# A constants' table without its last 32 columns, and the stacked identities computed on the chip

### Which function is being tuned?

```
def moe(h, router_w, router_b, w_gate, w_up, w_down):
    scores = jax.nn.sigmoid((h @ router_w).astype(jnp.float32))
    ...                                   # group-limited top 2 of 16 experts, gates
    hid = jnp.einsum('bld,edf->blef', h, w_gate)
    up = jnp.einsum('bld,edf->blef', h, w_up)
    act = jax.nn.silu(hid) * up * gates[..., None].astype(h.dtype)
    return jnp.einsum('blef,efd->bld', act, w_down)

for l in range(DEPTH):                    # for the context tokens, then for the latent ones
    sh1, sc1, g1, sh2, sc2, g2 = modulation(cond, l)
    h = rmsnorm(x, norm_g[l, 0]) * (1 + sc1) + sh1
    out = ...                             # even_mixer or odd_mixer
    x = x + g1 * out
    h = rmsnorm(x, norm_g[l, 1]) * (1 + sc2) + sh2
    x = x + g2 * moe(h, router_w, router_b, moe_w_gate[l], moe_w_up[l], moe_w_down[l])
```

### Which lines change?

fold4 leaves the table, and so do the 16 columns of zeros behind it: const is 592 columns wide instead of 624. fold4 becomes a buffer of 16 columns of its own, allocated behind gates. VectorE fills it, after it has copied parR, with the sum of the identity's four blocks of columns 0, 32, 64 and 96, each 16 columns wide, in three additions with two drains between them.

```diff
@@ shape_constants
                                    np.tile(np.arange(P, dtype=np.float32) + 1, (P, 1)),
-                                   np.tile(NE - np.arange(NE, dtype=np.float32), (P, 1)),
-                                   np.tile(np.eye(32, NE, dtype=np.float32), (4, 1)),
-                                   np.zeros((P, 16), np.float32)], axis=1)
+                                   np.tile(NE - np.arange(NE, dtype=np.float32), (P, 1))], axis=1)
@@ build
-        const = sb("const", 128 + 64 + 3 * 128 + 2 * NE + 16)
+        const = sb("const", 128 + 64 + 3 * 128 + NE)
...
         rank16 = const[:, 576:576 + NE]
-        fold4 = const[:, 576 + NE:576 + 2 * NE]
         rbias = sb("rbias", NE)[:, :]
...
         gates = sb("gates", TC * NE)[:, :].rearrange("p (c e) -> p c e", c=TC)
+        fold4 = sb("fold4", NE)[:, :]
         ps = ctx.enter_context(nc.psum_tensor("ps", [P, 8, 512], FP))
@@ the vector block
             v.wait_ge(s["par_tr"], 2)
             V.tensor_copy(parH[:, :], ps[:, 7, 0:48])
             V.tensor_copy(parR[:, :], ps[:, 7, 64:168]).then_inc(s["par_ev"], 1)
+            V.tensor_tensor(fold4, ident[:, 0:NE], ident[:, 32:32 + NE], ALU.add)
+            v.drain()
+            V.tensor_tensor(fold4, fold4, ident[:, 64:64 + NE], ALU.add)
+            v.drain()
+            V.tensor_tensor(fold4, fold4, ident[:, 96:96 + NE], ALU.add)
 
             v.wait_ge(s["filt_ld"], 48)
```

### What does the profiler show before the change?

How to read it: one execution, slowest core, us unless ns; L and a number is a source line. 1 busy time by engine, 2 the same in 40 slices (tenths; PEclk the granted TensorE clock), 3 DMA queues, 4 the chain that set the end, 5 groups by cost and what they waited for, 6 DMA issues and landing times.

```text
span 1181.4 us, 14696 instructions
## 1 busy us (share of the span) xinstructions
PE 1036.7 (88%) x5476; PEld 566.5 (48%) x5477; DVE 367.2 (31%) x777; ACT 239.8 (20%) x462; POOL 115.7 (10%) x185
## 2 busy tenths in 40 slices
PE   5998999888997899997789879996968997999793
PEld 1344554444445565653354445553446654655351
DVE  4523300546646310000001474477270000000018
ACT  1320100102504011110001141892141111011012
POOL 5030600030000020000000230000000001000120
PEclk9999999998998899998889889998989999999987
DMA  9989770456746398999999772221094999999993
GB/s 326 408 245 310 217 234 0 161 180 249 282 145 248 130 339 296 398 396 399 397 394 398 285 250 71 72 72 71 1 351 157 373 397 398 394 363 394 395 402 123
DMA packets 118748, 316.57 MB, mean 268 GB/s; under 512 B 8650, under 2 KB 9835, under 8 KB 112477
## 3 DMA queue, kind: packets, MB, share of 16 engines
q1 hardware_dynamic: 105584, 286.34, 65.2%
q0 software_dynamic: 10336, 27.44, 7.4%
q10 hardware_dynamic: 2764, 1.92, 0.6%
HBM read 300.37 MB, written 15.31 MB: 267 GB/s over the span
## 4 chain that ended last, share of the span: by engine, by line
PE 66%; DMA 11%; DVE 7%; ACT 5%; SPq 5%; issue 3%; DVEq 2%; POOL 0%; ACTq 0%; POOLq 0%
PE ps L523 22%; PE ps L771 18%; PE ps L682 7%; PE ps L803 7%; PE ps L752 6%; DMA W<-in_moe_w_up 6%; DMA mods<-in_ada_w 3%; SPq L332 2%; PE ps L553 2%; SPq L337 2%; PE ps L540 2%; DMA W<-y_rows,row_i 1%; DMA y_rows<-hT 1%; ACT hT L1133 1%; SPq L330 1%
## 5 line engine op out<-in xcount | busy, mean ns | idle before, releaser
L523 PE MATMUL ps<-hT,W 128*128 128x384 f32 (+1 forms) x596 | 199.5, 494 | 3.0 <-ACT hT L1133 3.0
L771 PE MATMUL ps<-W,hT 128*64 128x256 f32 x1280 | 150.2, 396 | 18.9 <-DMA W<-in_moe_w_up 17.9
L523 PEld LDWEIGHTS ps<-hT,W 128*128 128x128 f32 x596 | 113.2, 191 | 88.5 <-issue 11.4
L771 PE MATMUL ps<-W,mods 128*64 128x256 f32 x1152 | 134.6, 394 | 19.6 <-DMA W<-in_moe_w_up 15.8
L1627 DVE TENSOR_TENSOR mods<-mods,ps 128x256 f32<-128x256 f32 x38 | 15.5, 420 | 399.7 <-ACT mods L1190 399.7
L803 PE MATMUL ps<-W,mods 128*64 128x512 f32 x608 | 136.3, 593 | 0.0
L771 PEld LDWEIGHTS ps<-W,hT 128*64 128x64 f32 x1280 | 94.9, 143 | 70.5 <-issue 29.7
L771 PEld LDWEIGHTS ps<-W,mods 128*64 128x64 f32 x1152 | 84.9, 142 | 65.6 <-issue 29.0
L682 PE MATMUL ps<-W,hT 128*128 128x512 f32 x192 | 87.2, 612 | 10.7 <-DVE hT L1872 9.6
L803 PEld LDWEIGHTS ps<-W,mods 128*64 128x64 f32 x608 | 43.0, 137 | 75.5 <-issue 72.0
L752 PE MATMUL ps<-E,h 128*128 128x256 f32 x288 | 70.1, 405 | 9.8 <-DVE E L1556 7.4
(11 more groups left out here) (285 smaller groups left out, 946.5 us busy)
## 6 DMA issues: line engine op xcount, KB each, us to landing
W<-in_moe_w_gate SPq DMA_DIRECT2D x32, 2048.0 KB, 14.2
W<-in_moe_w_up SPq DMA_DIRECT2D x32, 2048.0 KB, 16.2
W<-in_moe_w_down SPq DMA_DIRECT2D x32, 2048.0 KB, 17.4
mods<-in_ada_w SPq DMA_DIRECT2D x30, 1024.0 KB, 5.1
W<-in_ada_w SPq DMA_DIRECT2D x18, 1024.0 KB, 9.9
W<-in_a_in_w SPq DMA_DIRECT2D x6, 2048.0 KB, 13.6
W<-in_c_in_w SPq DMA_DIRECT2D x4, 2048.0 KB, 8.6
y_rows<-hT POOLq DMA_DIRECT2D x44, 128.0 KB, 5.5
```

The lines of the kernel that those rows point to most:

```text
L523: last = nc.tensor.matmul(out, a, b, start=(i == 0), stop=(i == len(pairs) - 1))
L771: last = nc.tensor.matmul(ps[64 * fh:64 * fh + 64, B_GU[r], col:col + 256], tok[:, k // 4, k % 4, :], w[:, k, 256 * fh:256 * fh + 256], st ...
```

### How long did it take before?

| what | us |
|---|---|
| median of 3 runs | 1181.83 |
| lowest, highest | 1181.21, 1183.32 |
| the profiled execution's own time | 1182.99 |
| its span in the profile | 1181.4 |
| TensorE matmul busy | 1036.7 (88%) |
| VectorE busy | 367.2 (31%) |
| DMA moved | 316.57 MB, mean 268 GB/s |

### What did the forecast say?

Expert stages were taken to wait for DMA weight loads, with nothing bound by VectorE at the change. Additions and table 0, buffer placement 6 us (half of 11): 1182 - 6 = 1176 us, 8 in 10 between 1160 and 1185.

### Did it help?

Change in run time: -1.2%.

| | us, median | range | ratio to before, 95% interval |
|---|---|---|---|
| before | 1181.52 (4 runs) | 1180.58 to 1183.32 | |
| after | 1167.30 (4 runs) | 1165.63 to 1171.28 | 0.9883 [0.9860, 0.9905] |

The changed kernel is 14.2 us faster, 1.2%. The direction was forecast, the size was not: 1176 us had been predicted, 5.8 us of gain.

What follows compares the result with a forecast made beforehand.

Steps and rivals of the forecast that it cites:

- the three additions cost nothing: On VectorE behind the copy into parR: about 0.6 us with two drains, inside 2.50 us of idle time, worth 0.
- the 8 of the prediction: The table's transfer was to lose 8 KB of 312, counted with the additions in the part worth 0.
- the gain would come from the place of the buffers: x to c0 move down 128 bytes to multiples of 512, quickening DMA writes of expert weights: 6 us.
- The bound on the rate: Expert weights, 201 MB, 506 us: 407 GB/s early against 398, 2.2%, would save 11 us if all from off-boundary rows.
- Taking half of the bound: Expert stages: 6 us of the 11 us taken, since TensorE soon becomes the limit.
- The way in which the time could have ended on the other side: Offset costs nothing in writes; shifted meetings of transfers and matmuls lower the granted clock: 1186 us; slower had chance 0.15.

### Why the direction was right and the size was not

The main cause: the change moves x, h, hT, mods, W, E and c0 down by 128 bytes per partition, from 128 bytes above a boundary of 256 to such a boundary, and rows that the DMA engines write from there on move faster. W is the buffer of the streamed weights. With full DMA engines (share 1.04) the expert weights arrive at 413 GB/s in place of 398 from 530 to 590 us. The trace's records of the single rows in that stretch show it too: a row of 2 KB took 88 ns before and 84 after, one of 4 KB 163 and 159 (means). The change with the buffers put back to their old places took 1180.64 us, as before (ratio 0.9994), and the kernel before with nothing but the buffers moved to multiples of 512 bytes took 1170.13 us (0.9890, where the change gave 0.9883). What the change does to the table and to fold4 is worth nothing that can be measured.

- That the three additions cost nothing held. They took 0.67 us, put at about 0.6, and VectorE still waited 1.92 us for TensorE behind them. The table's transfer lost 16 KB (312 to 296) and not the 8 of the prediction; nothing hung on it.
- That the gain would come from the place of the buffers, through the transfers of the expert weights, held. The first expert stage took 317.9 to 318.1 us in the three traces with W 128 bytes off, and 310.0 to 311.1 us in the five with W on a boundary of 256. The transfers set its length: TensorE's busy time in it went from 274.0 to 278.7 us among those five, and the stage's length did not follow. The prediction counted in multiples of 512 bytes, but 256 bytes above one gave 1169.67 us, so the boundary is 256.
- The bound on the rate was mis-sized, and this is the step that failed. It set the possible gain at 2.2% of the experts' 506 us, 11 us, from 407 GB/s in the early stretch against 398 in the experts'. But the early rows lay 128 bytes off as well, so their rate could not show what a row on the boundary reaches. Measured, 413 / 398 is 3.8%: 201 MB take some 18 us less than the 506.
- Taking half of the bound, since TensorE becomes the limit, was about right for W: putting W alone 128 bytes off took back some 9 us (0.9961 against 0.9883), about half of the 18. The half was worked out from no row, so that it fits is in part luck: the first expert stage gave 6.7 us, the second 6.0 after the change but 2.3 to 2.8 in the three traces of the kernel before with W on the boundary. TensorE's idle time for the up-projection was 32.1 to 34.6 us in the three traces with W off and 25.8 to 28.5 in the five others, so some 6 us of the gain are there; the rest is not split up. It does not come from the matmuls: those of the gate and up projections took 281.0 to 284.8 us with W off, 279.8 to 288.3 with W on the boundary.
- A term was left out: the 7168 rows of 256 bytes of the attention bias, loaded into the buffer E, which lay off the boundary too. They share the DMA engines with the modulation's weights from 85 to 105 us. Before, that stretch moved 243 and then 273 GB/s, TensorE waited 3.7 us for a modulation block and the granted clock of the second half was 0.83. With W alone off it moved 283 and 320 and the clock stayed at 1.00; with E alone off it moved 245 and 300, and the clock was 0.83. What that costs the kernel is not shown: with E alone off it took 1170.29 us, some 3 us more, with an interval that overlaps the change's, and in the trace the first expert weights were asked for at 361.2 us against 361.0 after the change. So of the 14.2 us some 9 are W's, and how the rest divides stays open.
- Something was given back. In the first 75 us of the second expert stage the granted clock was 0.89 after the change, 0.93 before, and about the same matmuls took 3.2 us more. In the two traces of the kernel before with all buffers moved it was 0.86, and there that stage, to the end, took 321 us, as it did with W alone off, where the change itself took 317.9 and the kernel before 323.9. So the second expert stage gains less surely than the first, and why its clock begins lower is open.
- The way in which the time could have ended on the other side, writes that ignore the offset and a lower clock, did not come about as a whole: the offset counts, and of the clock only that one stretch is shown to have got worse.

The rule that bears on it stands in the Trainium skill, "DMA: Bandwidth & Descriptors", section "How a descriptor splits into AXI transactions": a transaction begins on a 256-byte boundary, and a descriptor that starts off it pays for extra beats. The Trainium skill tells it of what a descriptor reads; here it is carried over to the side that is written. The traces agree with that: 256 bytes off the multiple of 512 ran at 413 GB/s, 128 bytes off at 397. An estimate by the counting of that section of the Trainium skill: a row of 2 KB that starts 128 bytes off needs 68 beats for 64, one of 4 KB 132 for 128, so the expert weights, two thirds of them in rows of 2 KB and one third in rows of 4 KB, need 5.2% more. Measured were 3.8%, with the same 4 ns more for a row of either length.

### What carries over to other kernels?

Before a table or a small buffer at the bottom of SBUF changes its width, work out where the large buffers behind it start, counted from the allocator's own first byte (16512 here): where DMA is full, 128 bytes cost 3.8% of its rate here, with rows of 2 and 4 KB. A small buffer moved ahead of them or behind is enough to set the place, and is also a quick test of whether a gain comes from an edit or only from the shift that it causes. And a rate can bound another only if both do not suffer from the same thing.

### What did the runs show of the hardware that was not expected?

- With full DMA engines, rows of 2 and 4 KB into SBUF moved 413 GB/s where they start on a boundary of 256 bytes, and 397 to 398 where they start 128 bytes off it. Each row took about 4 ns more off the boundary, whatever its length (88 against 84 ns, 163 against 159).
- Moving one buffer can slow a mix of transfers by more than that: from 85 to 95 us, where rows of 256 bytes go into E beside rows of 8 KB into W and mods, the rate was 280 to 287 GB/s with E on the boundary, and 240 to 245 with E 128 bytes off, whether W lay on it or not. How the loss divides is not resolved, as the 8 KB rows were slower too (450 ns on average from 80 to 110 us with E alone off, 416 after the change).
- TensorE did not notice the shift of the weights that it reads: the experts' down matmuls took 593 ns on average in every one of the traces.
